# A block of a hybrid diffusion backbone on eight cores: decay gates as the first job of the projections, modulation blocks and square sums on VectorE

**Profile.** The page is one execution under the profiler, slowest core; times in us unless marked ns, Lnnn a source line. Parts: engine busy times, 40 slices in busy tenths (PEclk is TensorE's granted clock), DMA queues, the critical chain, the costliest instruction groups (busy, mean ns, idle before and its releaser), DMA issues. The chain is left out here.

```text
span 1801.6 us, 26659 instructions; the slowest of 8 cores (1791.2 to 1801.6 us)
## 1 busy us (share of the span) xinstructions
PE 1545.2 (86%) x10286; PEld 1359.6 (75%) x10286; DVE 1045.9 (58%) x1898; ACT 905.6 (50%) x1491; POOL 353.2 (20%) x385
## 2 busy tenths in 40 slices
PE   6976999999959999950889888988988849799997
PEld 3353899999959888830878888887887849678886
DVE  0743455565435898973347656666656546586664
ACT  4320455555446889880455565555555524642222
POOL 0100000000000000000456556555655500000000
PEclk9987999999969999975799999999999979989999
DMA  7761422332132232205031021004000048347773
GB/s 241 236 214 44 148 97 104 130 106 87 51 128 83 65 97 74 68 9 175 5 117 19 10 80 51 13 11 116 19 10 13 1 129 276 98 152 247 246 246 117
DMA packets 69901, 186.01 MB, mean 103 GB/s; under 512 B 12384, under 2 KB 35040, under 8 KB 66576
## 3 DMA queue, kind: packets, MB, share of 16 engines
q1 hardware_dynamic: 59408, 158.05, 28.3%
q10 hardware_dynamic: 10368, 26.25, 4.0%
HBM read 162.69 MB, written 21.58 MB: 102 GB/s over the span
## 5 line engine op out<-in xcount | busy, mean ns | idle before, releaser
L1383 POOL TENSOR_TENSOR d_am<-d_at,d_level 128x512 fp32r<-128x512 f32 (+1 forms) x224 | 256.2, 1160 | 575.4 <-DVE d_at L1616 411.2
L1631 DVE TENSOR_TENSOR d_tt<-d_tt,d_ps_x 128x512 fp32r<-128x512 f32 (+1 forms) x192 | 123.5, 650 | 165.5 <-PE d_ps_x L1484 164.6
L612 PE MATMUL p_ps_d<-u_hi,p_w_hi 128*128 128x396 f32 (+3 forms) x640 | 198.7, 311 | 9.3 <-DVE p_w_lo L522 9.3
L612 PE MATMUL p_ps_d<-u_hi,p_w_lo 128*128 128x396 f32 (+3 forms) x640 | 197.0, 308 | 0.0
L612 PE MATMUL p_ps_d<-u_lo,p_w_hi 128*128 128x396 f32 (+3 forms) x640 | 196.4, 307 | 0.0
L1808 ACT ACTIVATE d_ut<-d_ps_u 128x512 fp32r<-128x512 f32 (+1 forms) x192 | 107.3, 570 | 176.4 <-PE d_ps_u L1489 170.5
L1803 ACT ACTIVATE d_xs<-d_ps_x 128x512 fp32r<-128x512 f32 (+1 forms) x224 | 124.5, 572 | 90.8 <-PE d_ps_x L1475 71.3
L1484 PE MATMUL d_ps_x<-d_xs,d_ut 128*128 128x256 f32 x720 | 121.4, 293 | 38.5 <-ACT d_xs L1803 37.5
L955 PE MATMUL l_ps_d<-u_hi,l_w_hi 128*128 128x256 f32 (+3 forms) x448 | 141.4, 316 | 13.0 <-DVE l_w_lo L522 13.0
L1484 PEld LDWEIGHTS d_ps_x<-d_xs,d_ut 128*128 128x128 f32 x720 | 99.3, 194 | 52.6 <-ACT d_xs L1803 52.0
L955 PE MATMUL l_ps_d<-u_hi,l_w_lo 128*128 128x256 f32 (+3 forms) x448 | 135.5, 303 | 0.0
(11 more groups left out here) (323 smaller groups left out, 3679.4 us busy)
## 6 DMA issues: line engine op xcount, KB each, us to landing
m_raw<-in_w_up SPq DMA_DIRECT2D x64, 512.0 KB, 4.6
p_raw<-in_w_in SPq DMA_DIRECT2D x32, 512.0 KB, 3.9
l_raw<-in_w_in SPq DMA_DIRECT2D x32, 512.0 KB, 3.8
m_raw<-in_w_down SPq DMA_DIRECT2D x32, 512.0 KB, 5.7
a_ada_w<-in_w_ada SPq DMA_DIRECT2D x14, 1024.0 KB, 9.6
m_raw<-in_w_merge SPq DMA_DIRECT2D x24, 512.0 KB, 12.8
g_ada_w<-in_w_ada SPq DMA_DIRECT2D x10, 1024.0 KB, 10.0
d_rbt<-decay_scratch SPq DMA_DIRECT2D x60, 128.0 KB, 4.0
```

Of the source, the lines that this page charges most:

```text
L612: mm = e.matmul(ps_d[no % 3][:, 0:width], wt[:, slot, k, :], u[:, k, c0:c0 + width], start=(i == 0), stop=(i == 3 * KT - 1))
L1383: e.tensor_tensor(by_two(am[half][:, l % 2], n), by_two(at[half], n), spread(level_mask[:, s:s + n // 2, l, :]), ALU.mult).then_inc(am_ok[ ...
L1631: e.tensor_tensor(tt[half][:, 0:n], tt[half][:, 0:n].bitcast(F32), of4(ps_x[half])[:, 0:n], ALU.add).then_inc(tt_ok[half], 1)
```

**Old kernel.**

| | us |
|---|---|
| time, median of 2 runs (1800.85 to 1813.55) | 1807.2 |
| the profiled execution's own time | 1803.5 |
| its span on the slowest core, core 6 | 1801.6 |
| the barrier after `norm_and_modulate`: about | 95 |
| the first weight load of `project` is issued | 176.6 |
| the last issue of a store in `project` | 511.6 |

**Computes.**

```python
silu_c, silu_cc = jax.nn.silu(c), jax.nn.silu(c_ctx)
m_x = jnp.split(silu_c @ w_ada[l] + b_ada[l], 6, axis=-1)      # 1024 x 6144 weights
m_c = jnp.split(silu_cc @ w_ada[l] + b_ada[l], 6, axis=-1)
u = modulate(rmsnorm(h, g_pre_mix[l]), m_c[0], m_c[1], m_x[0], m_x[1], n_ctx)
q, k, v, z, a, b, xl, yl, mg = jnp.split(u @ w_in[l], split_at, axis=-1)
# in gated_deltanet: a, b have 2 directions x 8 heads = 16 columns each
g = -jnp.exp(a_log) * jax.nn.softplus(a + dt_bias)
beta = jax.nn.sigmoid(b)
# in delta_rule_chunked
g = jnp.cumsum(g.reshape(*lead, n, CHUNK), axis=-1)
# later: m_x[2] gates the mixers' output, m_x[3], m_x[4] modulate the second sub-layer, m_x[5] gates its output
```

**Patch.** In `norm_and_modulate` ScalarE squares the first feature tile into an accumulator, VectorE adds the other seven squares to it, and TensorE sums over partitions once. The parameters are loaded second on ScalarE's queue. Only the first 8 modulation blocks are made there. ScalarE makes the `ut` tile of k = 2, 4, 6, and VectorE makes all second parts, none of which GpSimd makes any more.

The stage `decay_gates` and its barrier are gone. Its projection is job 0 of `project`, with the usual weight split; its other steps are spread over the heads' loops, done with tokens on the partitions (128 x 160) in place of 32 x 1280. The remaining 16 modulation blocks are made in `project` too, two in each head, for the latent stream only: VectorE multiplies the 8 feature tiles of a block by `silu_c` and adds them up, and four one-column matmuls sum over the partitions. Their weights come through one buffer. `project` has 4 split and 3 raw weight buffers in place of 5 and 5.

```diff
-        UT_BY_SCALAR, LO_BY_POOL = (3, 6), (2, 5)
+        UT_BY_SCALAR = (2, 4, 6)
...
                 e.dma_start(xt[:, k], io["xt"][:, k]).then_inc(x_in[k], 16)
-            for i in range(ADA_NORM):
+            for i in range(ADA_FIRST):
                 ada.load(e, i, io["w_ada"][i])
-                if i == ADA_FIRST:
-                    e.dma_start(halo[:], io["halo"]).then_inc(halo_in, 16)
-                    e.dma_start(sh.core[:], io["core"]).then_inc(core_in, 16)
+            e.dma_start(halo[:], io["halo"]).then_inc(halo_in, 16)
+            e.dma_start(sh.core[:], io["core"]).then_inc(core_in, 16)
             e.wait_ge(core_in, 16)
...
         @block.scalar
         def _(e):
-            for k in range(1, KT, 2):
+            e.dma_start(xt[:, 1], io["xt"][:, 1]).then_inc(x_in[1], 16)
+            e.dma_start(sh.par[:], io["par"]).then_inc(par_in, 16)
+            for k in range(3, KT, 2):
                 e.dma_start(xt[:, k], io["xt"][:, k]).then_inc(x_in[k], 16)
-            e.dma_start(sh.par[:], io["par"]).then_inc(par_in, 16)
             for k in range(KT):
                 if k == KT // 2:
                     e.wait_ge(par_in, 16)
                     e.activation(sh.silu_c[:, :, 0], sh.par[:, P_C:P_C + KT], ACT.Silu).then_inc(silu_ok, 1)
                     e.activation(sh.silu_c[:, :, 1], sh.par[:, P_C_CTX:P_C_CTX + KT], ACT.Silu).then_inc(silu_ok, 1)
                 e.wait_ge(x_in[k], 16)
-                wait(e, sum_mm, k - 1)
-                e.activation(sq[:, k % 2], xt[:, k], ACT.Square).then_inc(sq_ok, 1)
-            e.wait_ge(sum_mm, KT)
+                if k == 0:
+                    e.activation(acc[:], xt[:, 0], ACT.Square).then_inc(sq_ok, 1)
+                else:
+                    wait(e, acc_ok, k - 2)
+                    e.activation(sq[:, k % 2], xt[:, k], ACT.Square).then_inc(sq_ok, 1)
+            e.wait_ge(sum_mm, 1)
...
         def _(e):
             e.wait_ge(const_in, 16)
-            for k in range(KT):
-                e.wait_ge(sq_ok, k + 1)
-                for g, (c0, n) in enumerate(GROUPS):
-                    mm = e.matmul(ps_ss[:, g, 0:n], sh.ones, sq[:, k % 2, c0:c0 + n], start=(k == 0), stop=(k == KT - 1))
-                mm.then_inc(sum_mm, 1)
+            e.wait_ge(acc_ok, KT - 1)
+            for g, (c0, n) in enumerate(GROUPS):
+                mm = e.matmul(ps_ss[:, g, 0:n], sh.ones, acc[:, c0:c0 + n], start=True, stop=True)
...
+            mm.then_inc(sum_mm, 1)
...
         def _(e):
             e.memset(sh.eps[:, 0:1], EPS).then_inc(eps_ok, 1)
             e.memset(sh.eps[:, 1:2], P * EPS).then_inc(eps_ok, 1)
+            for k in range(1, KT):
+                e.wait_ge(sq_ok, k + 1)
+                wait(e, acc_ok, k - 1)
+                e.tensor_tensor(acc[:], acc[:], sq[:, k % 2], ALU.add).then_inc(acc_ok, 1)
             ada.copy_rows(e, 0)
             e.wait_ge(rs_ok, 1)
...
-                if k not in LO_BY_POOL:
-                    second_part(e, k)
-                if k in (2, 5):
-                    ada.copy_rows(e, PAIRS_FIRST + k // 3)
+                second_part(e, k)
             clear_halo(e, sh.u_lo)
-            ada.copy_rows(e, PAIRS_NORM - 1)
-            e.wait_ge(ada.turned, PAIRS_NORM)
-            modulation_sum(e, sh, ada.ps_m[:, 4 * ADA_FIRST:4 * ADA_NORM], ADA_FIRST, ADA_NORM)
...
         @block.gpsimd
         def _(e):
-            for k in LO_BY_POOL:
-                second_part(e, k)
             clear_halo(e, sh.u_hi)
...
-        w = WeightSlots(nc, sh, ctx, "p", 5, 5)
+        w = WeightSlots(nc, sh, ctx, "p", 4, 3)
         AHEAD = w.slots - 1
...
         vrow = sb("p_vrow", [P, NCH, P])
+        ab = vc[0:64]
+        small = sb("p_small", [P, 32, 2])
+        gb = sb("p_gb", [P, NCH, 64])
+        g_x, g_em, g_up, g_rec = (sb(f"p_g_{x}", [P, NCH, 16]) for x in ("x", "em", "up", "rec"))
+        tot, diff = g_x, g_em
+        neg_a = sb("p_g_neg_a", [P, 16])
+        grow = sb("p_g_rows", [16, 4 * P])
+        ada_w = sb("p_ada_w", [P, KT, ADA_COLS])
...
-        JOBS = [(kind, h) for h in range(HEADS) for kind in KINDS]
+        JOBS = [("ab", 0)] + [(kind, h) for h in range(HEADS) for kind in KINDS]
...
         CHUNKS_OF = ((0, 4), (4, 8), (8, 10))
         SIDE = []
+        G_COLUMNS, G_CUM, G_TOTAL, G_ROWS = 0, 3, 4, (5, 6, 7)
         for h in range(HEADS + 1):
             if h:
-                SIDE += [("kr", h - 1, i) for i in range(3)] + [("vr", h - 1, i) for i in range(3)]
+                SIDE += [("kr", h - 1, i) for i in range(3)] + [("vr", h - 1, i) for i in range(3)] + [("ada", h - 1, 0)]
+            if h == G_COLUMNS:
+                SIDE += [("gt", 0, i) for i in range(2)]
+            if h in (G_CUM, G_TOTAL):
+                SIDE += [("gc", h, 0)]
+            if h in G_ROWS:
+                SIDE += [("gr", h, 0)]
             if h < HEADS:
                 SIDE += [("qn", h, 0)] + [("kn", h, i) for i in range(4)]
         side_no = {s: n for n, s in enumerate(SIDE)}
...
+        ada_after = {1: 0, 7: 1} | {4 * h + 5 + 2 * b: 2 * h + b for h in range(1, HEADS) for b in range(2)}
+        tri = lambda d: sh.consts[:, 2 + d]
+        last_row = lambda d: sh.consts[:, 4 + d]
...
         def _(e):
-            for n, (kind, h) in enumerate(JOBS):
-                w.load(e, n, io["w_in"][BLOCK_OF[kind] + h])
+            for n in range(max(ada_after) + 1):
+                if n < len(JOBS):
+                    kind, h = JOBS[n]
+                    w.load(e, n, io["w_ab"] if kind == "ab" else io["w_in"][BLOCK_OF[kind] + h])
+                if n == 1:
+                    e.dma_start(ab[32:64], io["gate_mask"]).then_inc(mask_in, 16)
+                    e.dma_start(small[:].rearrange("p r t -> p (r t)"),
+                                io["small"].rearrange("r t -> (r t)").unsqueeze(0).broadcast_to([P, 64])).then_inc(small_in, 16)
+                if n in ada_after:
+                    i = ada_after[n]
+                    wait(e, ada_ok, i)
+                    e.dma_start(ada_w[:], io["w_ada"][ADA_FIRST + i]).then_inc(ada_in, 16)
...
+                e.wait_ge(ada_ok, 2 * h + 2)
+                side_free("ada", h, 0)
+                for i in range(4):
+                    mm = e.matmul(bank_of("ada", h, 0)[:, i:i + 1], ada[:, i // 2, (i % 2) * P:(i % 2) * P + P], sh.ones[:, 0:1],
+                                  start=True, stop=True)
+                mm.then_inc(side_ps, 1)
+            def gate_columns():
+                e.wait_ge(evac, len(GROUPS))
+                e.wait_ge(mask_in, 16)
+                for i in range(2):
...
+                    for c in range(5):
+                        at = (5 * i + c) * P
+                        tr = e.transpose(bank_of("gt", 0, i)[:, c * 64:c * 64 + 64], ab[:, at:at + P], sh.ident[0:64, 0:64])
+                    tr.then_inc(side_ps, 1)
+            def gate_sums(h):
...
+                if kind == "k" and h == G_COLUMNS:
...
+                if kind == "k" and h in (G_CUM, G_TOTAL):
+                    gate_sums(h)
+                if kind == "k" and h in G_ROWS:
+                    gate_rows(h)
                 if kind == "v":
                     query_sums(h)
...
+            def modulation_part(i):
+                e.wait_ge(ada_in, 16 * i + 16)
+                wait(e, side_ps, side_no["ada", i // 2 - 1, 0] + 1 if i >= 2 else 0)
+                dst = ada[:, i % 2]
+                for k in range(KT):
+                    scalar = sh.silu_c[:, k, 0:1]
+                    if k == 0:
+                        e.tensor_scalar(dst, ada_w[:, k], scalar, None, ALU.mult).then_inc(ada_step, 1)
+                    else:
+                        e.wait_ge(ada_step, (KT - 1) * i + k)
+                        e.scalar_tensor_tensor(out=dst, in0=ada_w[:, k], scalar=scalar, in1=dst, op0=ALU.mult,
+                                               op1=ALU.add).then_inc(ada_ok if k == KT - 1 else ada_step, 1)
+            def modulation(h):
+                e.wait_ge(side_ps, side_no["ada", h, 0] + 1)
+                e.wait_ge(side_ok, side_no["ada", h, 0])
+                at = 2 * ADA_FIRST + 4 * h
...
+            def gate_inputs():
...
+                e.wait_ge(small_in, 16)
+                e.tensor_tensor(g_x[:], gb[:, :, 0:16], of_heads(small[:, 0:16, 1]), ALU.add).then_inc(gate_v, 1)
+                e.tensor_copy(sh.ident_r[:, 0], sh.ident)
+                e.tensor_scalar(sh.ident_r[:, 1], sh.ident, -1.0, None, ALU.mult)
...
+            def gate_tail():
+                e.wait_ge(gate_s, 3)
+                e.tensor_scalar(g_up[:], g_em[:], 1.0, None, ALU.add).then_inc(gate_v, 1)
+                e.tensor_scalar(neg_a[:], neg_a[:], -1.0, None, ALU.mult).then_inc(gate_v, 1)
+                e.wait_ge(gate_v, 2)
+                e.reciprocal(g_rec[:], g_up[:]).then_inc(gate_v, 1)
+                e.scalar_tensor_tensor(out=g_em[:], in0=g_up[:], scalar=-1.0, in1=g_em[:], op0=ALU.add, op1=ALU.subtract).then_inc(gate_v, 1)
```

(172 more changed lines are left out.)

210 lines of the change are left out of this document (21 added, 189 removed).

**Outcome.** Change in run time: -3.3%.

The changed kernel took 1745.96 us (median of 9 runs, 1743.38 to 1749.58), the kernel before 1804.97 us (median of 8). The ratio is 0.967, with a 95% interval of 0.966 to 0.969: 3.3% faster, 59 us.

The account below looks back on a forecast made before the run. The prediction took TensorE to bound the first stage and projections, and a chain of small steps the gate stage between. Its terms, -91 + 14 + 6 + 6 = -65 us, gave 1742 us, range 1726 to 1766 us.

Parts of the forecast that it names:

- About 82 us lie between the stages: Between the first stage and the projections, the gate stage's chain of small steps takes about 82 us, which the change removes.
- The first stage ends 9 us earlier: In the first stage, modulation blocks start about 5 us earlier, and second parts no longer shared with GpSimd give 4 us.
- the 5 us for the sums: First stage: one addition on VectorE replacing 8 rounds of sums lets the modulation blocks start about 5 us earlier.
- the 4 us for the second parts: First stage: VectorE no longer shares second parts with GpSimd, where it took 2150 ns each; estimated gain 4 us.
- The gate job costs 14 us: Gate projection as a job on the projections' path: 14 us added, behind a start the projections paid anyway.
- 6 us of small work on TensorE: In the projections, small transposes and products on TensorE add about 6 us.
- 6 us of new waits: In the projections, with shallower weight buffers, an allowance of 6 us for new waits.
- The way to no gain: In the projections, all 62 us of VectorE block work delays what TensorE waits for: 1804 us; within 2%, chance 0.07.

**Why the prediction was right.**

The prediction was 1742 us, with a range of 1726 to 1766 us; 1746 us were measured, 59 us less than the kernel before. The main cause of the outcome is that the gate stage is gone from the path: on the slowest core its 81.4 us between the first stage and the projections became 0, while the projections grew by only 25.4 us with all the work that they took over. Another 5 us come from the first stage, and 1 us is lost behind the projections.

- **About 82 us lie between the stages.** Right: 81.4 us. The prediction did not say how much of them is blocks and how much is chain. With the ten modulation blocks left out of the gate stage the kernel before got 18 us faster, and the stage was still 58.9 us long. It is mostly a chain: load and weight split, 16 us of projection, a run of steps, most of them on VectorE, for which TensorE waits 22 us, transposes and sums that take turns with VectorE, a store. Leaving the blocks out gives less than a third of the stage.
- **The first stage ends 9 us earlier, 5 by the sums and 4 by second parts off GpSimd.** This is the step that was mis-sized: 5.0 us were measured. Of the 5 us for the sums, 2.8 us came. The blocks started 3.4 us earlier (34.67 for 38.08 us). The sum over partitions of the one accumulator takes 4.73 us for 8 instructions, on a TensorE that had done nothing yet, where the last 32 had taken 9.12 us at full pace; and the first 64 block instructions took 14.60 us for 13.97 us. With the sums put back on TensorE and the parameters loaded last again the changed kernel took 1749.05 us, 3.1 us more. Of the 4 us for the second parts, 1.1 us came: the writing of the two parts of the input went from 24.7 us (68.44 to 93.12) to 23.6 us (65.66 to 89.26). VectorE's subtractions did get shorter, from 2150 ns on average to 1529 ns, 3.7 us for six of them. But GpSimd's two came to VectorE, 3.1 us, and the prediction named no term for them. So VectorE's eight take 12.2 us now, where six took 12.9 us. It has one `ut` tile and the row copies of the moved blocks less to make, but it stands 3.7 us before the subtractions in place of 2.0 us, mostly for ScalarE, which makes a third `ut` tile and is never idle from 65.66 to 83.96 us. Another 1.2 us is the tail of the six blocks that left, which the prediction did not count.
- **The gate job costs 14 us.** It takes 16.4 us from its first matmul to the next job's, and part of that is the slow start that the projections had paid before: the clock is 0.55 from 90.2 to 102 us. Net of the earlier first matmul and the first head's better clock it is 14.6 us.
- **6 us of small work on TensorE and 6 us of new waits.** Together 10.9 us were measured in the heads' periods for the 12 us forecast, but split otherwise. With seven eighths of the blocks' vector instructions left out, 54.3 us of VectorE work, the changed kernel took 1743.23 us, 2.7 us less, and seven heads were 2.8 us shorter. So new waits are some 3 us, of which the trace shows 1.4 us as waits of TensorE for VectorE, and some 8 us are one-column products, transposes and sums on TensorE. That the sum of both came out near the forecast is in part luck: one was 2 us too small, the other 3 us too large.
- **The way to no gain, all 62 us of blocks exposed,** did not come about: 59.8 us of VectorE instructions (54.3 and 5.5 us) were added, and leaving out the 54.3 us gave back only some 3 us. VectorE had 20 of 50 us idle, and the blocks stand behind the weight parts that TensorE needs next. The page "VectorE: DVE Perf Modes" of the Trainium skill, section on the errata, says that each instruction with operands in SBUF pays a fixed time, so that long tiles are better. The trace agrees: 256 elements took 485 ns and 1313 took 1587 ns, about 1.04 ns an element and some 218 ns fixed; blocks made of such short pieces are cheap only where VectorE is idle.

The second parts in the kernel before, two of VectorE's beside those of GpSimd and one by itself:

```profile
75.68 2.96 POOL L259 TENSOR_TENSOR u_lo<-a_ut,u_hi 128x1316 fp32r<-128x1316 f32 x1 [75.24 <-DVE a_ut L297]
...
76.92 3.11 DVE L259 TENSOR_TENSOR u_lo<-a_ut,u_hi 128x1316 fp32r<-128x1316 f32 x1 [0.80 <-ACT a_ut L236]
...
81.20 1.53 DVE L259 TENSOR_TENSOR u_lo<-a_ut,u_hi 128x1316 fp32r<-128x1316 f32 x1
...
83.94 2.97 POOL L259 TENSOR_TENSOR u_lo<-a_ut,u_hi 128x1316 fp32r<-128x1316 f32 x1 [5.30 <-DVE a_ut L297]
...
84.63 3.67 DVE L259 TENSOR_TENSOR u_lo<-a_ut,u_hi 128x1316 fp32r<-128x1316 f32 x1 [0.25 <-ACT a_ut L236]
```

That the place of the blocks matters, and not only that they left the gate stage, shows where TensorE multiplies them in the same place of the heads, in one-column matmuls: 1828 us, 82 us more than on VectorE and slower than the kernel before. In the projections TensorE has no slack and VectorE has.

The new layout makes the gates' own steps shorter; what that is worth in time no run shows, since they lie beside TensorE's work now. The reciprocal of the gates took 8.14 us as 32x1280 and takes 1.15 us as 128x160:

```profile
125.25 8.14 DVE L431 RECIPROCAL g_rec<-g_up 32x1280 f32<-32x1280 f32 x1
...
193.12 1.15 DVE L644 RECIPROCAL p_g_rec<-p_g_up 128x160 f32<-128x160 f32 x1
```

The first row is of the kernel before, the second of the changed kernel. The Trainium skill says in "VectorE: DVE Perf Modes", in the part on reductions, that VectorE streams along the free dimension in 128 independent lanes; an eighth of the elements in each lane gives a seventh of the time here.

**What to carry to other kernels.**

Look for stages in which no engine is busy for long, by the distance between the first load of one stage and the first of the next, and fold their chain into a neighbour that is bound by one engine, step by step, each step placed where its input has long been ready. Give the moved work to the engine that is idle in that neighbour, and check it with a run that leaves the work out: here 54 us of it cost 3 us. When work is taken off a second engine, count what comes back to the first: here six subtractions of 2150 ns became eight of 1529 ns, and only 0.7 us of VectorE's time was saved. A round of sums moved off TensorE gave less than its busy time here, as the first instructions behind an idle TensorE took twice as long.

**What the runs showed of the hardware.**

- With TensorE busy and almost no gap, a row of 62 one-column matmul instructions brought its granted clock down to the 1.2 GHz level after some 4 us, and it stayed down for about 10 us, over the start of matmuls of 260 columns (starts 0.217 us apart, for 0.12 us at full clock). The cost was about 5 us in each head. The page "TensorE: Matmul & The Clock Gate" of the Trainium skill, in its part on the clock gate, ties the clock to how busy TensorE has been. In these rows the profile counts TensorE busy for 4.00 of 4.00 us from 221 to 225 us, with the clock at 0.69, so the profile's busy time did not tell that the clock would fall. The timeline of that kernel:

```profile
217.99 8.69 PE L488 MATMUL p_ps_x<-silu_c,p_ada_w 128*128 128x1 f32 x60
226.74 0.59 PE L492 MATMUL p_ps_x<-consts 128*128 128x1 f32 x2
227.19 0.57 PE L450 MATMUL p_ps_d<-u_hi,p_w_hi 128*128 128x260 f32 x1
227.55 0.42 PE L450 MATMUL p_ps_d<-u_hi,p_w_lo 128*128 128x260 f32 x1
227.77 0.42 PE L450 MATMUL p_ps_d<-u_lo,p_w_hi 128*128 128x260 f32 x1
```

- A one-column matmul instruction with its weight load costs 0.103 us of TensorE at full clock. One of 128 columns of the same fp32 kind costs nearly the same (0.109 us for those on `p_kc`), so having one column in place of 128 gained next to nothing. In the projections, whose operands are fp32r, one of 260 columns costs 0.12 us.
- The first matmuls behind an idle TensorE ran at half pace though the profile shows a granted clock of 1.00 there: in the changed kernel eight instructions of the sums took 4.73 us from 30.01 us on, 0.59 us each, where 32 of the same kind took 9.12 us, 0.29 us each, in the kernel before. At this place the record of the granted clock does not tell the pace.
- A VectorE subtraction of 128x1316 took 3.11 and 3.67 us beside one of GpSimd on tiles of the same kind and 1.53 us by itself; the GpSimd ones took 2.97 us.
